# A block-transposed T on VectorE in the delta levels of a decoder layer

**Profile.** How to read it: one execution, slowest core, us unless ns; L and a number is a source line. 1 busy time by engine, 2 the same in 40 slices (tenths; PEclk the granted TensorE clock), 3 DMA queues, 4 the chain that set the end, 5 groups by cost and what they waited for, 6 DMA issues and landing times. The chain is left out here.

```text
span 2181.2 us, 19317 instructions
## 1 busy us (share of the span) xinstructions
PE 1607.1 (74%) x5420; PEld 845.1 (39%) x5420; DVE 1465.2 (67%) x3504; ACT 497.7 (23%) x1355; POOL 830.1 (38%) x733
## 2 busy tenths in 40 slices
PE   5999669777866777776767786667667565777767
PEld 3548559765423332333333343323333232332321
DVE  3224454333388779979789888799577776784854
ACT  1213232112114321243112342212111111111211
POOL 0001034310043443344434444333766556562442
PEclk9999879766989798888888899899778787789989
DMA  4201030015479999989999899999899999999997
GB/s 188 80 4 39 29 122 1 1 42 211 137 320 375 381 416 419 393 326 413 418 419 419 325 419 412 418 420 420 299 399 417 417 417 383 418 394 410 389 420 317
DMA packets 111218, 667.67 MB, mean 306 GB/s; under 512 B 13132, under 2 KB 18540, under 8 KB 41288
## 3 DMA queue, kind: packets, MB, share of 16 engines
q0 software_dynamic: 83456, 587.24, 66.4%
q1 hardware_dynamic: 27656, 79.19, 9.7%
HBM read 657.59 MB, written 12.29 MB: 307 GB/s over the span
## 5 line engine op out<-in xcount | busy, mean ns | idle before, releaser
L1717 POOL DMA_INDIRECT ex_uv<-in_peer_uv_dram,ex_pick x544 | 669.3, 1230 | 879.9 <-PE ex_out L1810 353.9
L1810 PE MATMUL ex_out<-ex_uv,ex_diag 128*128 128x512 f32 (+1 forms) x1404 | 763.3, 688 | 289.8 <-ACT ex_diag L1789 260.1
L1732 DVE CUSTOM_DVE_ANT_0 ex_uv<-ex_uv,ex_xn 128x1024 f32<-128x1024 f32 x544 | 656.4, 1220 | 170.6 <-DMA ex_uv<-in_peer_uv_dram,ex_pick 163.4
L1810 PEld LDWEIGHTS ex_out<-ex_uv,ex_diag 128*128 128x128 f32 (+1 forms) x1404 | 272.9, 207 | 712.3 <-ACT ex_diag L1789 423.3
L1751 DVE SCALAR_TENSOR_TENSOR ex_hres<-ex_uv,ex_w,ex_hres 128x1024 f32<-128x1024 f32 x193 | 246.3, 1276 | 0.0
L1777 ACT ACTIVATE ex_ge<-ex_dots 128x2 f32<-128x2 f32 x272 | 55.3, 203 | 806.1 <-DVE ex_dots L1732 805.9
L1789 ACT ACTIVATE ex_diag<-sc_ident,ex_w 128x128 f32<-128x128 f32 x319 | 124.5, 391 | 200.0 <-DVE ex_w L1742 199.8
L1995 PE MATMUL r_pq<-ex_ring,r_xnT 128*128 128x512 f32 (+1 forms) x160 | 83.8, 665 | 26.3 <-DMA ex_ring<-in_peer_wq_dram 18.2
L1152 POOL DMA_INDIRECT sa_region<-in_cache_rows_dram,sa_page_row x64 | 72.0, 1126 | 21.4 <-issue 19.2
L398 PE MATMUL pj_acc<-sw_w_rest,sh_mixX 128*128 128x512 f32 (+3 forms) x160 | 64.5, 546 | 0.0
L333 DVE COPY sh_h_tok<-pj_acc 128x512 f32<-128x512 f32 (+3 forms) x10 | 5.7, 572 | 79.1 <-PE pj_acc L398 79.1
(11 more groups left out here) (463 smaller groups left out, 2153.1 us busy)
## 6 DMA issues: line engine op xcount, KB each, us to landing
ex_ring<-in_peer_wq_dram SPq DMA_DIRECT2D x40, 512.0 KB, 10.6
ex_ring<-in_w_o_dram SPq DMA_DIRECT2D x24, 512.0 KB, 10.7
ex_uv<-in_peer_uv_dram,ex_pick POOLq DMA_INDIRECT x544, 13.5
pj_w_conv<-in_w_in_dram SPq DMA_DIRECT2D x3, 2048.0 KB, 8.0
sw_w_rest<-in_w_in_dram SPq DMA_DIRECT2D x5, 912.0 KB, 16.2
as_win<-in_win_rows_dram SPq DMA_DIRECT2D x8, 512.0 KB, 7.9
out_dram<-in_state_win_kv_dram SPq DMA_DIRECT2D x1, 4064.0 KB
sg_cs<-in_w_in_dram SPq DMA_DIRECT2D x3, 912.0 KB, 10.1
```

The source lines that it names most:

```text
L1717: pool.indirect_dma_start(self.uv[:, j % SLOTS, :], None, self.I["peer_uv"], bass.IndirectOffsetOnAxis(self.pick[:, m % 2, k:k + 1], 0))\
L1732: dve.tensor_tensor_reduce(u, u, self.xn[:, m % 2, :], 1.0, 0.0, ALU.mult, ALU.add, self.dots[:, n // BATCH % 2, at:at + 1])\
L1810: mm = pe.matmul(self.out[0:r, half, :], self.diag[:, i % D_SLOTS, 0:r], self.uv[:, s, c:c + 512], start=(j == ours[0]), stop=(j == ours[-1]))
```

**Timings so far.**

| | us |
|---|---|
| time, median of 3 runs (lowest, highest) | 2172.02 (2162.55, 2184.38) |
| span of the profiled execution | 2181.2 |
| stretch of the delta levels, 324 to 396 us | 72.0 |
| TensorE matmuls busy in that stretch | 69.17 |
| VectorE busy | 31.36 |
| ScalarE busy | 14.63 |
| GpSimd busy | 40.95 |
| granted TensorE clock, 324 to 372 us and 372 to 396 us | 0.94 and 1.00 of full |

**Task.**

```python
def gated_delta_chunked(q, k, v, g, beta, s0):
    ...
    decay = jnp.where(causal, jnp.exp(jnp.where(causal, diff, 0.0)), 0.0)
    kb = kc * bc[..., None]
    lmat = jnp.where(strict, jnp.einsum('bnhid,bnhjd->bnhij', kb, kc) * decay, 0.0)
    eye = jnp.eye(C, dtype=jnp.float32)
    tmat = lax.linalg.triangular_solve(eye + lmat, jnp.broadcast_to(eye, lmat.shape),
                                       left_side=True, lower=True)
    u = tmat @ (vc * bc[..., None])
    w = tmat @ (kb * jnp.exp(gc)[..., None])
    ...
    def step(s, xs):
        u_i, w_i, a_i, qd_i, kd_i, gl_i = xs
        v_new = u_i - w_i @ s
        o_i = qd_i @ s + a_i @ v_new
        s = s * gl_i[..., None, None] + jnp.swapaxes(kd_i, -1, -2) @ v_new
        return s, o_i
    ...

def decoder_layer(x, pos0, conv_buf, s0, kv_past, win_buf, rel_bias, ...):
    xn = rmsnorm(x, norm1)
    h = xn @ w_in
    conv_out, new_conv = causal_conv(h[..., OFF_CONV:OFF_Z], conv_buf, gdn_conv_w)
    ...
    o_g, s_new = gated_delta_chunked(qg.astype(jnp.float32), kg.astype(jnp.float32),
                                     vg.astype(jnp.float32), gdec, beta, s0.astype(jnp.float32))
    ...
    hres = x + jnp.concatenate([o_g, o_n], axis=-1) @ w_o
    y = hres + peer(rmsnorm(hres, norm2), peer_wq, peer_subkeys, peer_u, peer_v)
    return y, kv_new, new_win, new_conv, s_new.astype(dt)
```

**Patch.** In levels 1 to 4, whose blocks grow up to 32, TensorE no longer computes Y^T T. VectorE subtracts into U, waits for its own subtraction by a new semaphore (`u_ok`), and transposes U into T in blocks of 32 by 32: one instruction for the four heads of a prompt tile, and one for each head of the 32-row tile. In level 5 nothing changes. In level 6, the last, neither the product nor the subtraction for T is made.

```diff
--- before.py
+++ after.py
@@ -435,6 +435,7 @@
 
 LEVELS = int(math.log2(P))
 SAMPLE_LEVELS = int(math.log2(DEC_SEQ))
+BY_BLOCK = 5
 
 
 def masks_stage(nc, I, O, S):
@@ -573,7 +574,7 @@
         s0 = flat[:, 0:at].rearrange("p (b h n) -> p b h n", b=DEC_BATCH, h=GH)
         kx, qx = (flat[:, at + i * 1024:at + (i + 1) * 1024].rearrange("p (h b n) -> p h b n", h=GH, b=DEC_BATCH)
                   for i in range(2))
-        zs_ok = a.sem("zs_ok")
+        zs_ok, u_ok = a.sem("zs_ok"), a.sem("u_ok")
         small_in, s0_in, stored = a.sem("small_in"), a.sem("s0_in"), a.sem("stored")
         dv_chain, pl_chain, ac_chain = a.sem("dv_chain"), a.sem("pl_chain"), a.sem("ac_chain")
         (nrm_e, root_ok, gates_in, exp_ok, g_ok, gc_mm, gc_ok, egc_ok, fac_ok) = (a.sem(n) for n in (
@@ -697,9 +698,18 @@
             for q, (lv, m) in enumerate(items):
                 r = ROWS[m]
                 dve.wait_ge(uy_mm, q + 1)
-                dve.tensor_tensor(U[0:r, m, :, 0:r], U[0:r, m, :, 0:r], pb[2 + q % 2][0:r, :, 0:r], ALU.subtract)
-                dve.tensor_tensor(T[0:r, m, :, 0:r], T[0:r, m, :, 0:r], pb[4 + q % 2][0:r, :, 0:r], ALU.subtract)\
-                    .then_inc(ut_ok, 1)
+                last = dve.tensor_tensor(U[0:r, m, :, 0:r], U[0:r, m, :, 0:r], pb[2 + q % 2][0:r, :, 0:r], ALU.subtract)
+                if lv < BY_BLOCK:
+                    last.then_inc(u_ok, 1)
+                    dve.wait_ge(u_ok, 1 + sum(items[i][0] < BY_BLOCK for i in range(q)))
+                    for h in range(GH if r < P else 1):
+                        some = slice(h, h + 1) if r < P else slice(0, GH)
+                        last = dve.transpose(T[0:r, m, some, 0:r].rearrange("p h n -> p (h n)"),
+                                             U[0:r, m, some, 0:r].rearrange("p h n -> p (h n)"))
+                elif lv < LEVELS - 1:
+                    last = dve.tensor_tensor(T[0:r, m, :, 0:r], T[0:r, m, :, 0:r], pb[4 + q % 2][0:r, :, 0:r],
+                                             ALU.subtract)
+                last.then_inc(ut_ok, 1)
 
             for n, m in enumerate(scan):
                 r = ROWS[m]
@@ -937,9 +947,9 @@
                 if q >= 2:
                     pe.wait_ge(ut_ok, TILES + q - 1)
                 for h in range(GH):
-                    pe.matmul(pb[2 + q % 2][0:r, h, 0:r], T[0:r, m, h, 0:r], Y[0:r, q % 2, h, 0:r],
-                              start=True, stop=True)
-                for h in range(GH):
+                    mm = pe.matmul(pb[2 + q % 2][0:r, h, 0:r], T[0:r, m, h, 0:r], Y[0:r, q % 2, h, 0:r],
+                                   start=True, stop=True)
+                for h in range(GH if BY_BLOCK <= lv < LEVELS - 1 else 0):
                     mm = pe.matmul(pb[4 + q % 2][0:r, h, 0:r], Y[0:r, q % 2, h, 0:r], T[0:r, m, h, 0:r],
                                    start=True, stop=True)
                 mm.then_inc(uy_mm, 1)
```

**Estimate beforehand.** TensorE was taken to bound the levels. Leaving out its products for T gives 14.5 us before level 6 and about 1.6 us in the tail, 16.1 us in sum; forecast 2156 us, range 2142 to 2170 us.

**After the run.** Faster: a run takes 0.68% less time than it did.

| | median us | runs | lowest to highest |
|---|---|---|---|
| kernel before | 2176.38 | 11 | 2162.55 to 2197.04 |
| changed kernel | 2164.21 | 11 | 2158.13 to 2170.98 |

The ratio over all runs is 0.9932, with a 95% interval of 0.9908 to 0.9955. On a time of 2176 us that is 14.8 us less, between 9.8 and 20.0 us; the two medians alone differ by 12.2 us. The profiled execution of the changed kernel has a span of 2166.5 us, 14.7 us under the 2181.2 us of the span before.

What follows compares the result with a forecast made beforehand.

Steps and rivals of the forecast that it cites:

- one TensorE product of 0.90 us: Levels: TensorE sets the pace of 2.68 us an item; without the product for T it is about 1.79 us.
- 14.5 us were forecast: Levels before level 6: sixteen products of 128 rows at 0.90 us and a small one at 0.2 us left out.
- one term from no row: Levels: the small product of 32 rows, estimated at 0.2 us.
- room for the transposition: VectorE in the levels: transposition about 0.7 us, at one element a lane and cycle like the subtraction; TensorE still sets the pace.
- 1.5 us were forecast: VectorE per item: 0.69 us for U, a short wait and the transposition sum to about 1.5 us.
- slow transposition of 3 us: VectorE would set 3.7 us an item, ending at about 2187 us; chance 0.04 for slower by over 1%.
- The last level gave 1.6 us: Tail from the last mask: GpSimd's line 843 and copies hold it, so it shrinks by about 1.6 us, not 4.
- The gain reached the end: Levels come ahead of every gather with nothing else beside them, so the 16.1 us reach the end nearly whole.
- The two terms: 14.5 us by the time level 6 begins and about 1.6 us in the tail, 16.1 us together.

**Why the prediction held.**

**TensorE bounded the levels, and the product for T was its cost.** The prediction took an item (one level of one tile) from 2.68 to 1.79 us for want of one TensorE product of 0.90 us; the changed kernel runs at 1.79 us. Nothing else in the change does this: with the product computed again and read by nobody, VectorE still transposing, the pace went back to 2.68 us, and the stretch from the first Y product to the scan went from 53.45 back to 68.05 us. With the product four times an item it took 5.36 us. This is the main cause of the measured gain: 17 products left out in levels 1 to 4 shorten the levels by 14.42 us (58.07 to 43.65), and 14.5 us were forecast. That sum takes 2.68 / 3 = 0.893 us for each of sixteen products; with the 0.90 us that the forecast names it would be 14.6. Its one term from no row, 0.2 us for the product of the 32-row tile, was low: 0.34 us from start to start in a run that makes it.

**VectorE had room for the transposition.** No row had priced it, and the prediction put it at 0.7 us by likening it to the subtraction of the same size, a likeness that no row had shown and that came true; it took 0.71 us for 128 by 512 floats. From the start of the subtraction into U to the end of the transposition, VectorE needs 1.43 us of each 1.79 us item (346.90 to 348.33), where 1.5 us were forecast. The slow transposition of 3 us, which could have made the kernel slower, did not come. The Trainium skill, page "VectorE: DVE Perf Modes", section "The three transpose paths", says that VectorE transposes blocks of 32 by 32 independently and not a matrix of 128 by 128, and gives 311 ns for 128 by 128 of bf16. The first would be why the form serves only the levels with blocks up to 32; no run here tries it on larger ones. No run here has the bf16 case either: the trace shows 711 ns for 128 by 512 of float32.

**The last level gave 1.6 us and not its four products.** The prediction read from the profile before that GpSimd's work after the last mask ended just ahead of the scan, and that it would hold the scan once TensorE and VectorE were faster. The tail, from the Y product that frees the last mask to the scan, went from 11.36 to 9.80 us, and the scan was released by GpSimd's last copy, 2.5 us after VectorE had ended. Leaving T out of the last level alone gave the same 9.79 us. With GpSimd's 16 small copies moved from behind the last mask into its idle time during the levels, the tail fell to 7.76 us, so it was indeed the copies that held it.

**The gain reached the end.** The two terms together are 15.98 us in the traces, against 16.1 us forecast, and the whole time fell by 14.8 us (9.8 to 20.0). The gathers of the experts, which fill the rest of the time, only start earlier: from the first gather to the end it is 1568.8 us before and 1568.2 us after, though traces of kernels that do the same there lie between 1564.3 and 1575.9 us, so an agreement to 0.6 us is luck. A shift the other way also passed through: with TensorE's product made four times over, 41.4 us were added in the levels and the tail, and the whole kernel was 1.7% slower (1.05 to 2.4%).

**The absolute time came out 8 us above the forecast.** 2156 us were forecast and 2164.21 us measured. The change was taken off 2172.02 us, the median of three runs; eleven runs put the kernel before at 2176.38 us, 4.4 us higher. The other 3.9 us are the 12.2 us between the two medians against the 16.1 us forecast, which is less than the scatter of the runs can tell: the eleven of the kernel before lie between 2162.55 and 2197.04 us.

**What the prediction did not see.** It took the scan after the levels as unchanged. In the trace of the changed kernel TensorE idled 3.32 us ahead of the scan, the granted clock was at its lower level, 0.50, when the scan began, and the first two groups of the scan took 2.05 and 1.92 us in place of 1.16 and 1.06 us. Over the whole stretch from the scan to the first gather no loss is seen, 216.8 us against 217.5 us. But that stretch is no constant: it was 203 to 218 us long over eight traces, shorter the higher the granted clock 20 us into the scan (203.1 us at 0.91, 205.6 at 0.86, 217.5 at 0.50). What goes with the clock there, up to 14 us, is as much as the levels gave, and the prediction had no term for it.

**What stays open.** The whole times of the experiments do not add up as well as their levels. With the product made again and only the last level without T, the kernel measured 0.9969 (0.9946 to 0.9992) of the time before, where its levels explain 0.9993; some 5 us are unexplained. The other five experiments lie off their levels the same way, by 3 to 10 us, whatever they leave out; three of them have their levels' value inside their interval all the same, and two are single runs. All six were set against two sets of runs of the kernel before whose medians were 2184.06 and 2185.14 us, 8 to 9 us above the 2176.38 us measured beside the changed kernel, so a slow set of runs of the kernel before would explain a difference common to all of them. That it does was not shown. The traces offer a second candidate, the stretch from the scan to the first gather, which was shorter in all six (203 to 212 us) than in the traces of the kernel before and the changed one (217.5 and 216.8 us). The clock differs from run to run of one kernel, and the time with it: of thirteen runs of the kernel before, the two with the highest mean granted clock (0.866 and 0.868) took 2171.73 and 2174.90 us, and the two with the lowest (0.853) took 2187.59 and 2189.86 us. The Trainium skill, page "TensorE: Matmul & The Clock Gate", section "What's actually happening", says that the warm-up of the clock varies from run to run for the same kernel; these thirteen runs agree in that their mean clock differs. But the ten runs with the product made again had the same mean clock as those thirteen (0.859), so the mean clock of whole runs does not explain their 5 us.

**What to carry to other kernels.**

Where one engine is busy without a gap and the others wait for it in every step, a piece of its work is worth its full pace even if another engine takes it over, as long as the sum on that engine stays under the new step: here 0.90 us came off TensorE, and VectorE needs 1.43 us in a step of 1.79 us. At the end of such a loop, count what each engine still has to do after its last turn: the engine with the longest list sets the tail, and work that does not depend on the loop can be moved from there into its waits. When the gain is under 1% of the time, read it from its stretch in the trace, and look at the granted clock there: levels with the same work came out within 1 us of each other, and the clock at their start accounts for it, while whole times of the kernel before lie up to 34 us apart.

**What the runs showed of the hardware.**

Waiting for its own result cost VectorE little: the transposition that waits by a semaphore for the subtraction ahead of it started 0.72 us after that one's start (346.90 to 347.62), 0.03 us after its end, and a subtraction that waits for nothing started 0.60 us after it (363.88 to 364.48), 0.09 us before its end. The second instructions of the two pairs differ, so the 0.12 us between them is the price of the wait only as far as these pairs show.

The same 3.3 us of idle time ahead of the scan was followed by the lower clock in the changed kernel (first group 2.05 us) and by the higher one in the kernel that only leaves out the last level's T (1.13 us), so the length of a wait did not tell which clock comes after it.

The clock also rose sooner or later at the start of the same levels. The third group of products, some 3.2 to 3.6 us after the first, took 1.48 to 1.69 us in five traces and 1.06 us, its time at the upper level, in the other three, and levels with the same work differ by up to 1 us for it.
